# The angles of a state space scan: the product of time and rate moved from DVE to ACT, rounding and remainder in two DVE operations of 512 columns

**Profiler page.** One profiled execution on the slowest core, in us unless ns is written; L12 is line 12 of the kernel. 1 busy time (PEld: TensorE's weight loads), 2 busy tenths in 40 slices (PEclk: granted clock), 3 DMA queues, 4 the chain that ended last, 5 costly groups with the idle time before them and its releaser, 6 DMA issues.

```text
span 3610.2 us, 49831 instructions
## 1 busy us (share of the span) xinstructions
PE 3435.0 (95%) x19694; PEld 2926.5 (81%) x19694; DVE 2166.6 (60%) x2377; ACT 1622.4 (45%) x1740; POOL 321.9 (9%) x411
## 2 busy tenths in 40 slices
PE   5899889999999999999999899999999899999998
PEld 1786678888888888888888798888888788888886
DVE  0774657775566655545554589995455655545555
ACT  0333356653455455533444445553443555434443
POOL 1110000000000000000000146651000000000000
PEclk7899999999999999999999999999899999999999
DMA  9998657776666667976665655667225566666664
GB/s 397 301 340 301 208 175 227 223 228 214 184 185 195 189 178 175 203 204 189 186 186 191 172 140 149 167 159 246 83 98 194 154 186 185 188 195 186 186 187 139
DMA packets 813373, 712.54 MB, mean 197 GB/s; under 512 B 13127, under 2 KB 742527, under 8 KB 805696
## 3 DMA queue, kind: packets, MB, share of 16 engines
q1 hardware_dynamic: 787840, 627.09, 58.7%
q0 software_dynamic: 20624, 79.44, 7.7%
q10 hardware_dynamic: 4784, 4.27, 0.4%
HBM read 698.94 MB, written 11.80 MB: 197 GB/s over the span
## 4 chain that ended last, share of the span: by engine, by line
PE 78%; DVE 11%; DMA 4%; ACT 4%; issue 3%; POOL 1%; ACTq 0%; DVEq 0%; SPq 0%
PE ps L2261 24%; PE ps L2262 12%; PE ps L2329 8%; PE ps L2330 8%; PE ps L2333 8%; DVE w_lo L1287 4%; ACT w_hi L792 3%; DMA stage<-in_w_ada 2%; PE ps L2280 2%; PE ps L2281 2%; PE ps L2282 2%; PE ps L2259 2%; PE ps L2293 1%; PE ps L2489 1%; PE ps L2294 1%
## 5 line engine op out<-in xcount | busy, mean ns | idle before, releaser
L1287 DVE TENSOR_TENSOR w_lo<-stage,w_hi 128x2048 fp32r<-128x2048 f32 x528 | 1215.7, 2303 | 1078.8 <-ACT w_hi L792 1077.9
L792 ACT ACTIVATE w_hi<-stage 128x2048 fp32r<-128x2048 f32 x528 | 1010.9, 1915 | 1509.5 <-PE ps L2259 620.2
L2261 PE MATMUL ps<-xt,w_hi 128*128 128x512 f32 x3960 | 1417.9, 400 | 11.3 <-DVE w_lo L1287 10.0
L2262 PE MATMUL ps<-xt,w_lo 128*128 128x256 f32 x3960 | 1114.7, 281 | 0.0
L2261 PEld LDWEIGHTS ps<-xt,w_hi 128*128 128x128 f32 x3960 | 747.3, 189 | 188.7 <-DVE w_lo L1287 14.4
L2262 PEld LDWEIGHTS ps<-xt,w_lo 128*128 128x128 f32 x3960 | 751.0, 190 | 11.9
L2329 PE MATMUL ps<-w_hi,hid_hi 128*128 128x512 f32 x1152 | 449.2, 390 | 5.9 <-DVE w_lo L1287 5.9
L2330 PE MATMUL ps<-w_lo,hid_hi 128*128 128x512 f32 x1152 | 448.3, 389 | 0.0
L2280 PE MATMUL ps<-xt,w_hi 128*128 128x256 f32 x1184 | 345.3, 292 | 25.8 <-DVE w_lo L1287 23.4
L2333 PE MATMUL ps<-w_hi,hid_lo 128*128 128x512 f32 x1152 | 354.6, 389 | 0.0
L2281 PE MATMUL ps<-xt,w_hi 128*128 128x256 f32 x1184 | 338.7, 286 | 0.0
(11 more groups left out here) (415 smaller groups left out, 3658.1 us busy)
## 6 DMA issues: line engine op xcount, KB each, us to landing
stage<-in_w_in SPq DMA_DIRECT2D x92, 1024.0 KB, 5.7
stage<-in_w_up SPq DMA_DIRECT2D x88, 1024.0 KB, 5.8
stage<-in_ffn_w_gate SPq DMA_DIRECT2D x88, 1024.0 KB, 5.6
stage<-in_ffn_w_up SPq DMA_DIRECT2D x88, 1024.0 KB, 5.6
stage<-in_ffn_w_down SPq DMA_DIRECT2D x88, 1024.0 KB, 5.4
stage<-in_w_ada SPq DMA_DIRECT2D x48, 1024.0 KB, 8.7
stage<-in_w_down SPq DMA_DIRECT2D x44, 1024.0 KB, 5.0
late<-in_w_ada POOLq DMA_DIRECT2D x64, 512.0 KB, 6.6
```

Source lines behind the costliest of these rows:

```text
L792: act.activation(w_hi[:, u % 2 * UNIT:(u % 2 + 1) * UNIT], slot(u % SLOTS), ACT.Copy).then_inc(hi_made, 1)
L1287: dve.tensor_tensor(w_lo[:, part], slot(u % SLOTS), w_hi[:, part].bitcast(F32), ALU.subtract).then_inc(split_made, 1)
L2261: pe.matmul(dst, wh, both(k), start=k == 0, stop=False)
L2262: last = pe.matmul(dst[:, T:2 * T], wl, chunk(xt_hi, k), start=False, stop=False)
```

**Old kernel.**

| | before |
|---|---|
| median of 3 runs | 3611.27 us (3608.41 to 3616.64) |
| span of the profiled execution | 3610.2 us |
| TensorE matmul busy (PE) | 3435.0 us, 95% |
| VectorE busy (DVE) | 2166.6 us, 60% |
| ScalarE busy (ACT) | 1622.4 us, 45% |
| GpSimd busy (POOL) | 321.9 us, 9% |
| PE, in the chain that ended last | 78% |
| DVE, in the chain that ended last | 11% |

**Computes.**

```python
def _s5(u, a_re, a_im, log_dt, b_re, b_im, c_re, c_im, d_skip):
    ...
    dt = jnp.exp(log_dt)[:, None]
    lam_re = jnp.minimum(a_re, -1e-4)
    lam_im = a_im
    mag = jnp.exp(lam_re * dt)
    ab_re = mag * jnp.cos(lam_im * dt)
    ab_im = mag * jnp.sin(lam_im * dt)
    ...
    bu_re = jnp.einsum('btgc,gpc->tbgp', ug, bb_re)
    bu_im = jnp.einsum('btgc,gpc->tbgp', ug, bb_im)
    ...
    _, _, x_re, x_im = lax.associative_scan(_ssm_combine, (a_r, a_i, bu_re, bu_im), axis=0)
```

**Patch.** The product of time and rate is made by ACT into `trig` (an activation Copy with a scale for each partition), two operations of 256 columns a pair, ahead of DVE; in ACT's program it stands after the `waves` of the pair before. DVE then adds the rounding constant over 512 columns into `ct`, and in a second operation over 512 columns takes the constant off again and subtracts the product. The remainder has the opposite sign, and the sine's scale takes the other sign for it. DVE's `ct` is the scratch of `make_c`. `angle` now waits for `turn_made` instead of `cos_made`, and at its end for its own `ang_made`.

```diff
@@ -1089,13 +1089,24 @@
         ffn(1, enter_ffn1, after_post(4))
         pc = lambda i: par[:, i * ST:(i + 1) * ST]
 
+        def turns(pr):
+
+            if pr == 0:
+                act.wait_ge(S["s5_in"], 16 * N_S5)
+            else:
+                act.wait_ge(S["cos_made"], pr)
+            for e in range(2):
+                last = act.activation(trig[:, e * T:(e + 1) * T], trow[:, :], ACT.Copy,
+                                      scale=pc(5)[:, 2 * pr + e:2 * pr + e + 1])
+            last.then_inc(S["turn_made"], 1)
+
         def waves(pr):
 
             at = slice(pr % 2 * 512, (pr % 2 + 1) * 512)
             act.wait_ge(S["ang_made"], pr + 1)
             if pr >= 2:
                 act.wait_ge(S["back_made"], pr - 1)
-            link.then(act.activation(sine[:, at], trig[:, :], ACT.Sin, scale=6.283185))
+            link.then(act.activation(sine[:, at], trig[:, :], ACT.Sin, scale=-6.283185))
             link.then(act.activation(trig[:, :], trig[:, :], ACT.Abs))
             act.activation(cosine[:, at], trig[:, :], ACT.Sin, scale=-6.283185,
                            bias=par[:, 16 * ST:16 * ST + 1]).then_inc(S["cos_made"], 1)
@@ -1161,8 +1172,11 @@
                 act.activation(pc(6), pc(5), ACT.Sin, scale=6.283185)
                 link.then(act.activation(pc(7), pc(5), ACT.Sin, scale=3.1415925))
                 act.activation(pc(7), pc(7), ACT.Square, scale=math.sqrt(2)).then_inc(S["p_act"], 1)
+            elif t == 6:
+                turns(0)
             elif t == 7:
                 waves(0)
+                turns(1)
                 take_b(0)
             elif t == 9:
                 act.wait_ge(S["g_made"], 2)
@@ -1170,6 +1184,8 @@
             for s in range(16):
                 if t == slot_start(s) + 1 and s < 15:
                     waves(s + 1)
+                    if s < 14:
+                        turns(s + 2)
                 if t == slot_start(s) + 2:
                     if s < 15:
                         take_b(s + 1)
@@ -1918,19 +1934,11 @@
 
         def angle(pr):
 
-            if pr:
-                dve.wait_ge(S["cos_made"], pr)
-            for e in range(2):
-                last = dve.tensor_scalar(trig[:, e * T:(e + 1) * T], trow[:, :],
-                                         pc(5)[:, 2 * pr + e:2 * pr + e + 1], ROUND, ALU.mult, ALU.add)
-            link.then(last)
-            link.then(dve.tensor_scalar(trig[:, :], trig[:, :], ROUND, None, ALU.subtract))
-            for e in range(2):
-                part = slice(e * T, (e + 1) * T)
-                last = dve.scalar_tensor_tensor(out=trig[:, part], in0=trow[:, :],
-                                                scalar=pc(5)[:, 2 * pr + e:2 * pr + e + 1],
-                                                in1=trig[:, part], op0=ALU.mult, op1=ALU.subtract)
-            last.then_inc(S["ang_made"], 1)
+            dve.wait_ge(S["turn_made"], pr + 1)
+            link.then(dve.tensor_scalar(ct[:, :], trig[:, :], ROUND, None, ALU.add))
+            dve.scalar_tensor_tensor(out=trig[:, :], in0=ct[:, :], scalar=ROUND, in1=trig[:, :],
+                                     op0=ALU.subtract, op1=ALU.subtract).then_inc(S["ang_made"], 1)
+            dve.wait_ge(S["ang_made"], pr + 1)
 
         def make_c(c):
 
```

More of the change, by code:

```diff
@@ L272, in build @@
         s5_in p_act p_dve bn_made bt_made bt_copied cw_made
-        ang_made cos_made bu_made scan_made back_made y_made y_sum y_hi y_lo
+        turn_made ang_made cos_made bu_made scan_made back_made y_made y_sum y_hi y_lo
         cc_made rot_made xs_made sg_in glu_a glu_e glu_r wo_sum wo_hi mixed_made
```

**Predicted.** DVE, full and stretched beside POOL, was taken to bound the scan, with only TensorE's waits to win. From 3,611 us, 14 us of waits and 1 us of clock came off: 3,596 us, range 3,588 to 3,605.

**After the run.** New time over old: 0.9974, so close to no change.

| | before | after |
|---|---|---|
| median of 11 runs | 3609.67 us (3602.9 to 3616.64) | 3597.18 us (3594.88 to 3604.17) |
| ratio to before, with 95% interval | 1 | 0.9974 (0.9965 to 0.9983) |
| span of the profiled execution | 3610.2 us | 3593.0 us |
| DVE busy, instructions | 2166.6 us, 2377 | 2137.3 us, 2329 |
| ACT busy | 1622.4 us | 1636.3 us |

The kernel is faster by 12.5 us at the medians. The two profiled executions differ by 17.2 us, but only 10.8 of that lies in the scan; 3.3 us lie before it and 3.1 us behind it, where the programs are the same but for ACT's first two products. The scan is what the rest of this document compares. It holds 217.0 of POOL's 321.9 us before, two thirds and not almost all.

What follows compares the result with a forecast made beforehand.

Steps and rivals of the forecast that it cites:

- DVE bounds the scan, held by POOL: In the scan's projection DVE is full, 49.55 of 50 us, its angle operations stretched while POOL works on the same memory.
- What counts is their number: Beside POOL, DVE's angle operations cost by their number, not their columns; two such operations take about 2.8 us.
- 67 us off DVE: Angle operations in the scan: 4.2 us a pair, or 67 us over 16 pairs, leaves DVE.
- I take off a quarter: Part of DVE's freed time is lost as following operations are held by POOL; a quarter off leaves 14 us.
- 14 us off TensorE's waits: TensorE's 18.3 us of waits for DVE's w_lo and cw in the scan, less a quarter, are won: 14 us.
- 1 us for the clock: Granted clock, 0.93 in the stretch from 2,360 us, may give back up to 3.5 us if gaps close; 1 us counted.
- 18.3 us is nearly the ceiling: Only TensorE's waits for DVE in the 290 us from 2,110 on can be won, 18.3 us together.
- The way to the other side: ACT's products delay each pair's w_hi and w_lo up to 1.3 us; kernel ends about 3,621 us; chance of slower 0.04.

**Why the prediction was right in its time, and where its steps were off.**

The time, 3597.18 us, lies 1.2 us from the forecast of 3,596 us and inside the range. A gain of 15 us was forecast and 12.5 us measured. That the time came so near is in part luck: the time to start from was put at 3,611 us and is 3609.67 us over more runs, and two terms of the sum were off in opposite ways.

**DVE bounds the scan, held by POOL: right, and the main cause.** The prediction read from DVE's full windows and from operations that took 1.4 us whether they had 256 or 512 columns that DVE waits beside POOL. With POOL's six operations a pair cut from 512 to 64 columns, the old five angle operations fell from 6.97 to 2.2 us a pair, at their medians. The kernel before then took 3584.13 us and the changed one 3584.69 us, 0.01% apart with intervals of 0.13%, while with POOL at full length the change is worth 0.26% (3609.67 to 3597.18 us). The gain is DVE's: with the two DVE operations but without ACT's products (all but the first pair's) the kernel took 0.9976 of the time before, as against 0.9974 with the whole change, and with ACT's products but DVE's five operations as before 0.9999. So the main cause is that three operations fewer on DVE have to take turns with POOL in each pair.

**"What counts is their number": not as put.** The prediction took each operation beside POOL to cost about 1.4 us, whatever its columns. With three operations of 32 columns put back in front of each pair's two, TensorE's waits for DVE were 8.0 us from 2110 to 2400 us, near the 6.4 of the change and far from the 18.3 before. Some of the short ones were held to over 1 us and some passed in 0.17 us together with the next one, so DVE's time for the angle was 4.4 us a pair, for 2.9 with the change and 6.0 before. The ratio, 0.9985 (0.9976 to 0.9994), leaves out the time of before, but its interval overlaps that of the change (0.9965 to 0.9983): what they cost the kernel stays open.

**67 us off DVE, and "I take off a quarter": too much and too little.** The 67 us were worked out from medians, 6.97 us a pair before; the measured sum is 6.0 us a pair, as some operations were not held, and DVE's angle operations got 51.8 us shorter. Its busy time fell by 29.3 us only: 43% came back. That what follows would be held in turn was right. The products for `cw`, which follow in DVE's order, went from 9.4 to 24.3 us, as 27 of the 64 now overlap POOL's turning operations and 4 did before, and the remainders of y went from a mean of 0.97 to 1.42 us.

**14 us off TensorE's waits: mis-sized, 4.9 us measured.** In the scan they fell from 18.6 to 13.7 us. The waits for DVE fell from 18.6 to 6.4 us, by 12.2 us, which is nearly what was forecast, but a new one came up that the prediction did not have: 7.3 us for POOL. It is the other side of the same turns. POOL's six operations of a pair grew from a mean of 10.1 us to 11.3 us (the subtraction at L606 from 1.35 to 2.31 us, where DVE's `w_lo` now falls beside it), and TensorE reads their result.

**1 us for the clock: mis-sized the other way, 5.9 us measured.** The mean granted clock, 0.97, 0.97 and 0.93 in three windows of 50 us of the scan before, parts of them at the lower of its two levels, was 1.00, the upper one, in all after. (0.03 + 0.03 + 0.07) x 50 us is 6.5 us at most. The scan got 10.8 us shorter in the two traces: 4.9 us are waits, and with the same matmuls TensorE was busy for 5.9 us less (354.26 for 360.17 us). I put these 5.9 us down to the clock, as TensorE's program did not change: in the parts of the scan before with a granted clock of 0.50, 13.6 us together, TensorE was busy for 12.23 us, and at twice the clock that work would take about 6.1 us less, an estimate from that number. Each kernel has one trace, and no run sets the clock alone. "18.3 us is nearly the ceiling" fell with it: with POOL's operations cut to 64 columns the kernel before won 23.6 us (3607.75 to 3584.13 us), waits and clock together.

**The way to the other side, ACT's copies ahead of the next `w_hi`: did not come.** They take 0.50 us each, under the bound of 0.632 us. Alone they left the time at 0.9999 of before. Making them twice gave 0.9985 for 0.9974, with overlapping intervals: at that dose a cost of some 0.1% stays open.

**What to carry to other kernels.**

Where an operation's median is far above its shortest form and does not go with its columns, look at what another engine does in that time. Taking such an operation away is worth the time that it was held, less what the next operation in the program pays when it moves into its place: here 51.8 us came off the angle and 29.3 us off DVE. Count the operations that are really held, from their sum and not from the median. Look at both sides of the turns: relieving DVE here moved its long `w_lo` beside POOL's last operations and made POOL the new wait. Moving work to ACT, whose copies took 0.49 to 0.51 us whether POOL worked or not, showed no cost, and running two parts of a change separately told at once which of them paid.

**What the runs showed of the hardware that was not expected.**

- Of DVE's operations beside POOL only some are held. The sum `hval`, with an input in PSUM, took 0.468 to 0.482 us in all eight cases of the changed kernel (one of the kernel before, from 2242.36 us, lay inside a POOL operation from 2241.90 to 2243.59 us and took 0.48); `ps_lo`, with both inputs in SBUF, took 1.40 to 1.51 us beside POOL's turning operations and 0.43 us without. The Trainium skill, "SBUF — State Buffer", "Who interferes with whom", says that a DVE instruction with at most one SBUF input, outside the modes that use both ports, does not meet GpSimd; the `hval` row agrees. One SBUF input alone did not keep an operation free: `ct<-trig` has one, and took 0.42 us at its shortest and 1.44 at the median. Whether it ran in such a mode no run here shows.
- The holding goes both ways: POOL's product beside a `w_lo` of 2.27 us took 3.26 us, beside shorter DVE operations 1.48 us.
- Several short DVE operations can pass in one turn: behind one that was held, a second of 32 columns and the 512 columns of `ct` took 0.17 and 0.41 us, while POOL still had operations to run (in the kernel with three short operations put back).
- TensorE's granted clock fell below 1.00 in the scan (0.93 to 0.97 in three windows of 50 us before, in five with ACT's part alone) only in the two kernels that had all five of DVE's angle operations and POOL at full length; in the six others it was 1.00, the upper level, in all seven windows from 2110 to 2460 us. Each is one profiled execution.
